# Layer norms of the second block: last tile handled as a sum of prepared parts, one-step root, centring moved to GpSimd

**Profile.** How to read it: one execution, slowest core, us unless ns; L and a number is a source line. 1 busy time by engine, 2 the same in 40 slices (tenths; PEclk the granted TensorE clock), 3 DMA queues, 4 the chain that set the end, 5 groups by cost and what they waited for, 6 DMA issues and landing times.

```text
span 1654.0 us, 27617 instructions
## 1 busy us (share of the span) xinstructions
PE 1622.1 (98%) x11068; PEld 1477.6 (89%) x11068; DVE 1241.3 (75%) x1766; ACT 972.3 (59%) x1381; POOL 309.1 (19%) x307
## 2 busy tenths in 40 slices
PE   8999999999999999999999999999999999999997
PEld 6988888898888889998999999999998888888886
DVE  5565776656567656898875554799988898898897
ACT  6556675446657634555554443555558677777675
POOL 1231552123217501143120002132110000000000
PEclk9999999999999999999999999999999999999999
DMA  8632455555235554543435544543428898988993
GB/s 289 234 115 103 168 189 194 181 199 183 110 133 198 179 202 176 177 150 114 168 119 190 176 179 178 170 154 128 179 100 340 328 352 340 340 333 330 351 342 126
DMA packets 50198, 339.76 MB, mean 205 GB/s; under 512 B 5576, under 2 KB 7840, under 8 KB 10352
## 3 DMA queue, kind: packets, MB, share of 16 engines
q1 hardware_dynamic: 47344, 328.79, 54.0%
q0 software_dynamic: 2720, 9.13, 1.8%
HBM read 336.76 MB, written 1.13 MB: 204 GB/s over the span
## 4 chain that ended last, share of the span: by engine, by line
PE 90%; DVE 4%; ACT 3%; POOL 1%; issue 1%; DMA 0%; SPq 0%; DVEq 0%; POOLq 0%; ACTq 0%
PE bank L549 12%; PE bank L523 8%; PE bank L525 8%; PE bank L524 8%; PE bank L547 7%; PE bank L981 5%; PE bank L982 5%; PE bank L983 5%; PE bank L680 3%; PE bank L682 3%; PE bank L681 3%; PE bank L1014 2%; PE bank L1013 2%; PE bank L1012 2%; DVE wl L1723 1%
## 5 line engine op out<-in xcount | busy, mean ns | idle before, releaser
L1723 DVE TENSOR_TENSOR wl<-stg,wh 128x2048 fp32r<-128x2048 f32 x310 | 712.7, 2302 | 212.0 <-ACT wh L1223 209.8
L1223 ACT ACTIVATE wh<-stg 128x2048 fp32r<-128x2048 f32 x310 | 592.6, 1912 | 180.2 <-PE bank L983 82.5
L523 PE MATMUL bank<-xx,wh 128*128 128x272 f32 (+1 forms) x778 | 225.6, 290 | 0.0
L525 PE MATMUL bank<-xx,wl 128*128 128x272 f32 (+1 forms) x778 | 223.3, 287 | 0.0
L524 PE MATMUL bank<-xx,wh 128*128 128x272 f32 (+1 forms) x778 | 223.1, 287 | 0.0
L549 PE MATMUL bank<-xx,wh 128*128 128x512 f32 x448 | 159.7, 396 | 0.0
L549 PE MATMUL bank<-H,wh 128*128 128x512 f32 x434 | 151.3, 390 | 0.0
L524 PEld LDWEIGHTS bank<-xx,wh 128*128 128x128 f32 x778 | 147.5, 190 | 0.0
L981 PE MATMUL bank<-wh,GH 128*128 128x512 f32 (+3 forms) x400 | 147.5, 369 | 0.0
L523 PEld LDWEIGHTS bank<-xx,wh 128*128 128x128 f32 x778 | 146.3, 188 | 1.1 <-issue 0.7
L982 PE MATMUL bank<-wh,GL 128*128 128x512 f32 (+3 forms) x400 | 146.5, 366 | 0.0
(11 more groups left out here) (386 smaller groups left out, 3550.7 us busy)
## 6 DMA issues: line engine op xcount, KB each, us to landing
stg<-in_w SPq DMA_DIRECT2D x310, 1024.0 KB, 4.8
BT<-bias_scratch POOLq DMA_DIRECT2D x3, 1024.0 KB, 11.4
BT<-bias_scratch POOLq DMA_DIRECT2D x1, 2048.0 KB, 12.8
BB<-bias_scratch POOLq DMA_DIRECT2D x2, 1024.0 KB, 6.3
res<-in_x SPq DMA_DIRECT2D x1, 1024.0 KB, 6.4
stg<-in_w SPq DMA_DIRECT2D x2, 512.0 KB, 7.9
BB<-bias_scratch POOLq DMA_DIRECT2D x2, 512.0 KB, 7.0
out<-res SPq DMA_DIRECT2D x4, 256.0 KB, 3.1
```

The lines of the kernel that those rows point to most:

```text
L523: pe.matmul(out, wh, xh(kt), start=kt == 0, stop=False)
L525: ins = pe.matmul(out, wl, xh(kt), start=False, stop=kt == KT - 1)
L1223: act.activation(WH[u % NW][:, :], stg[u % NS][:, :], ACT.Copy).then_inc(*m.inc("w_high", u))
L1723: vec.tensor_tensor(WL[u % NW][:, :], stg[u % NS][:, :], WH[u % NW][:, :].bitcast(F32), ALU.subtract).then_inc(*m.inc("w_low_v", u))
```

**Timings so far.**

- time, median of 3: 1657.53 us (1656.67 to 1657.79)
- span of the profiled execution: 1654.0 us
- PE busy: 1622.1 us, 98%
- DVE busy: 1241.3 us, 75%
- ACT busy: 972.3 us, 59%
- POOL busy: 309.1 us, 19%
- chain that ended last, by engine: PE 90%, DVE 4%, ACT 3%, POOL 1%, issue 1%

**Computes.**

```python
def layer_norm(x, g, b):
    xf = x.astype(jnp.float32)
    mu = jnp.mean(xf, -1, keepdims=True)
    var = jnp.mean(jnp.square(xf - mu), -1, keepdims=True)
    y = (xf - mu) * lax.rsqrt(var + LN_EPS) * g.astype(jnp.float32) + b.astype(jnp.float32)
    return y.astype(x.dtype)
...
    h = layer_norm(jnp.concatenate([meta, x], axis=1), emb_ln_g, emb_ln_b)
    for i in range(DEPTH):
        ...                                  # u = h @ w_in, attention, convolution with a norm of its own
        h = layer_norm(ALPHA * h + mix, ln1_g[i], ln1_b[i])
        f = swiglu(h, ...) if i == 0 else moe_swiglu(h, ...)
        h = layer_norm(ALPHA * h + f, ln2_g[i], ln2_b[i])
```

**Modification.** The shift is taken off the last tile ahead of its product: `XC[6] = ALPHA * RES[7] - SH` before, and after the product one addition from PSUM finishes it, from which both the square and the mean's last matmul are taken. The mean's matmul chain thus sums tile 7 less its shift, and a further matmul adds what is missing (`XC[3]`, made by ScalarE), in place of `keep_warm(1)`. The square of the mean's deviation moves from VectorE (two operations) to ScalarE (one). Ln and Exp become one `Abs_reciprocal_sqrt`, in the four norms, the convolution norms and the last norm. The eight centred tiles, before eight VectorE operations from PSUM, are made by GpSimd from `RES` and an updated `SH` in SBUF.

```diff
@@ last_sums, TensorE @@
+                w.wait_ge(*m.of("shift_7", name))
+                pe.matmul(PS[b][:, 0:T], ones, XC[:, 3, :], start=True, stop=False)
                 w.wait_ge(*m.of("res_added", (name, KD - 2)))
-                pe.matmul(PS[b][:, 0:T], ones, RS, start=True, stop=False)
+                pe.matmul(PS[b][:, 0:T], ones, RS, start=False, stop=False)
                 v, old = bank((name, "var"), ("var_out", name))
                 vacant(old)
-                keep_warm(1)
-                w.wait_ge(*m.of("res", (stage, KD - 1)))
-                pe.matmul(PS[b][:, 0:T], ones, RES[:, KD - 1, 0:T], start=False, stop=True).then_inc(*m.inc("group", (name, "mean")))
+                w.wait_ge(*m.of("last_tile", name))
+                pe.matmul(PS[b][:, 0:T], ones, XC[:, KD - 2, :], start=False, stop=True).then_inc(*m.inc("group", (name, "mean")))
@@ shifted, guess, ScalarE @@
+                    act.activation(XC[:, 3, :], bank((name, "shift"))[:, 0:T], ACT.Copy, scale=(1.0 - KD) / P).then_inc(*m.inc("shift_7", name))
                 if nt == KD - 1:
-                    act.preload_act_table_set(LOG_EXP)
+                    act.preload_act_table_set(ROOT)
+                    w.wait_ge(*m.of("last_tile", name))
+                    act.activation(SQ[:, KD - 1, :], XC[:, KD - 2, :], ACT.Square, scale=D ** -0.5).then_inc(*m.inc("shifted_sq", (name, KD - 1)))
+                    return
...
+                w.wait_ge(*m.of("group", (name, "mean")))
+                act.activation(BC[:, :], bank((name, "mean"))[:, 0:T], ACT.Square, scale=1.0 / D).then_inc(*m.inc("mean_sq", name))
                 w.wait_ge(*m.of("var_out", name))
-                act.activation(SQ[:, 3, :], SQ[:, 2, :], ACT.Ln).then_inc(*m.step("table"))
-                w.wait_ge(*m.last("table"))
-                act.activation(BC[:, :], SQ[:, 3, :], ACT.Exp, scale=-0.5).then_inc(*m.inc("guess", name))
+                act.activation(BC[:, :], SQ[:, 2, :], ACT.Abs_reciprocal_sqrt).then_inc(*m.inc("guess", name))
@@ last_norm, ScalarE (the convolution norms likewise) @@
-                act.activation(SQ[:, 6, M:T], SQ[:, 5, M:T], ACT.Ln).then_inc(*m.inc("last_guess", "log"))
-                w.wait_ge(*m.of("last_guess", "log"))
-                act.activation(BC[:, M:T], SQ[:, 6, M:T], ACT.Exp, scale=-0.5).then_inc(*m.inc("last_guess", "root"))
+                act.activation(BC[:, M:T], SQ[:, 5, M:T], ACT.Abs_reciprocal_sqrt).then_inc(*m.inc("last_guess", "root"))
@@ VectorE @@
+            def less_shift(name, scale):
+                if scale is None:
+                    ins = vec.tensor_tensor(XC[:, KD - 2, :], RES[:, KD - 1, :], SH, ALU.subtract)
+                else:
+                    ins = vec.scalar_tensor_tensor(XC[:, KD - 2, :], RES[:, KD - 1, :], scale, SH, ALU.mult, ALU.subtract)
+                ins.then_inc(*m.inc("less_shift", name))
+            def last_tile(name, part, lo):
+                w.wait_ge(*m.of("less_shift", name))
+                vec.tensor_tensor(XC[:, KD - 2, lo:T], XC[:, KD - 2, lo:T], part, ALU.add).then_inc(*m.inc("last_tile", name))
...
             def shifted_norm(name, gname, l, low):
-                def centre(kt):
-                    vec.scalar_tensor_tensor(XC[:, kt, :], mean, -1.0 / D, RES[:, kt, 0:T], ALU.mult, ALU.add).then_inc(*m.inc("centred", (name, kt)))
...
-                vec.scalar_tensor_tensor(d, mean, 1.0 / D, SH, ALU.mult, ALU.subtract).then_inc(*m.step("v_step"))
-                w.wait_ge(*m.last("v_step"))
-                vec.tensor_tensor(d, d, d, ALU.mult).then_inc(*m.step("v_step"))
-                w.wait_ge(*m.last("v_step"))
+                w.wait_ge(*m.of("mean_sq", name))
                 w.wait_ge(*m.of("group", (name, "var")))
-                vec.scalar_tensor_tensor(v, var, LN_EPS, d, ALU.add, ALU.subtract).then_inc(*m.inc("var_out", name))
-                centre(0)
-                centre(1)
+                vec.scalar_tensor_tensor(v, var, LN_EPS, BC[:, :], ALU.add, ALU.subtract).then_inc(*m.inc("var_out", name))
+                vec.scalar_tensor_tensor(SH, mean, 1.0 / D, SH, ALU.mult, ALU.add).then_inc(*m.inc("mean_out", name))
                 w.wait_ge(*m.of("guess", name))
...
                     if kt < KD:
-                        w.wait_ge(*m.of("centred", (name, kt)))
+                        w.wait_ge(*m.of("centred_p", (name, kt)))
                         vec.scalar_tensor_tensor(SQ[:, kt, :], XC[:, kt, :], small(gname, l * KD + kt), BC[:, :], ALU.mult,
                                                  ALU.mult).then_inc(*m.inc("normed_y", (name, kt)))
-                    if kt == 0:
-                        centre(2)
-                    if 2 <= kt < KD - 1:
-                        centre(kt + 1)
@@ evac_o (evac_y and evac_d likewise), VectorE @@
+                    if nt == KD - 1:
+                        last_tile(f"n1{l}", bank((f"o{l}", nt))[:, 0:T - lo], lo)
                     vec.scalar_tensor_tensor(RES[:, nt, lo:T], RES[:, nt, lo:T], ALPHA, bank((f"o{l}", nt))[:, 0:T - lo], ALU.mult,
                                              ALU.add).then_inc(*m.inc("res", (f"o{l}", nt)))
                     shifted(f"n1{l}", nt)
+                    if nt == KD - 2:
+                        w.wait_ge(*m.of("y_out", (before, KD - 1)))
+                        less_shift(f"n1{l}", ALPHA)
@@ GpSimd @@
+            def centres(stage, name):
+                w.wait_ge(*m.of("mean_out", name))
+                w.wait_ge(*m.of("res", (stage, KD - 1)))
+                w.wait_ge(*m.of("var_out", name))
+                for kt in range(KD):
+                    pool.tensor_tensor(XC[:, kt, :], RES[:, kt, :], SH, ALU.subtract).then_inc(*m.inc("centred_p", (name, kt)))
```

More of the change, by code:

```diff
@@ L162 @@
 LOG_EXP = "natural_log_exp_and_others"
+ROOT = "abs_reciprocal_sqrt_and_small"
 HUGE = 3.0e38
@@ L762, in pump @@
                     if nt == 2:
-                        b, old = bank((name, "shift"), ("shift", name))
+                        b, old = bank((name, "shift"), ("shift_7", name))
                         vacant(old)
@@ L771, in last_sums @@
             def last_sums(stage, name):
-                b, old = bank((name, "mean"), ("centred", (name, KD - 1)))
+                b, old = bank((name, "mean"), ("mean_out", name))
                 if name == "n11":
@@ L1399, in shifted @@
                     act.activation(SH, bank((name, "shift"))[:, 0:T], ACT.Copy, scale=1.0 / P).then_inc(*m.inc("shift", name))
+                    if name == "mean_e":
+                        w.wait_ge(*m.of("res", ("f1", 3)))
+                    act.activation(XC[:, 3, :], bank((name, "shift"))[:, 0:T], ACT.Copy, scale=(1.0 - KD) / P).then_inc(*m.inc("shift_7", name))
                 if nt == KD - 1:
-                    act.preload_act_table_set(LOG_EXP)
+                    act.preload_act_table_set(ROOT)
+                    w.wait_ge(*m.of("last_tile", name))
+                    act.activation(SQ[:, KD - 1, :], XC[:, KD - 2, :], ACT.Square, scale=D ** -0.5).then_inc(*m.inc("shifted_sq", (name, KD - 1)))
+                    return
                 for kt in SHIFTED.get(nt, ()):
@@ L1524, in silu @@
                     w.wait_ge(*m.of("var_out", name))
-                    act.activation(SQ[:, 5, :], SQ[:, 4, :], ACT.Ln).then_inc(*m.step("table"))
-                    w.wait_ge(*m.last("table"))
-                    act.activation(BC[:, :], SQ[:, 5, :], ACT.Exp, scale=-0.5).then_inc(*m.inc("guess", name))
+                    act.activation(BC[:, :], SQ[:, 4, :], ACT.Abs_reciprocal_sqrt).then_inc(*m.inc("guess", name))
                     sp.one_ahead()
@@ L1924, in evac_y @@
                         w.wait_ge(*m.last("scaled"))
+                        if l == 1:
+                            last_tile("mean_e", XC[:, nt, M:T], M)
                     vec.tensor_tensor(RES[:, nt, M:T], RES[:, nt, M:T], XC[:, nt, M:T], ALU.add).then_inc(*m.inc("res", (st, nt)))
@@ L1931, in evac_y @@
                         shifted("mean_e", nt)
+                        if nt == KD - 2:
+                            less_shift("mean_e", None)
                 walk(KD, 32, evac_y)
@@ L1944, in shifted @@
                     sp.hold()
+            def less_shift(name, scale):
[7 more added lines that the diff above has]
+                vec.tensor_tensor(XC[:, KD - 2, lo:T], XC[:, KD - 2, lo:T], part, ALU.add).then_inc(*m.inc("last_tile", name))
             def shifted_norm(name, gname, l, low):
-                d, v, t = SQ[:, 1, :], SQ[:, 2, :], SQ[:, 3, :]
+                v, t = SQ[:, 2, :], SQ[:, 3, :]
                 mean, var = bank((name, "mean"))[:, 0:T], bank((name, "var"))[:, 0:T]
-                def centre(kt):
-                    vec.scalar_tensor_tensor(XC[:, kt, :], mean, -1.0 / D, RES[:, kt, 0:T], ALU.mult, ALU.add).then_inc(*m.inc("centred", (name, kt)))
-                w.wait_ge(*m.last("res"))
-                w.wait_ge(*m.of("group", (name, "mean")))
```

(18 more changed lines are left out.)

**Forecast.** TensorE, busy 98% of the span, was taken as the bound, so only its waits at norms count. Gains of 0.8 to 1.2 us against 2.5 to 4 us of centring loss gave about +2.4 us: 1660.0 us, range 1656.0 to 1664.5.

**Effect.** The edit hardly moved the run time (+0.49%).

The changed kernel took 1664.65 us (1664.22 to 1666.67, 4 runs) against 1657.1 us before: ratio 1.0049, 95% interval 1.0037 to 1.0061. It is slower by about 7.5 us, just above the upper end of the range.

A forecast was written before the change was run, and what follows sets the result against it.

The forecast's parts named there:

- TensorE is the bound and the intended gains are small: Whole kernel: TensorE busy 98% of the span, only its waits at norms count; gains together 0.8 to 1.2 us.
- The last norm gained what was forecast: Last norm: the second ScalarE operation saved lies on the path only there, about 0.4 us gained.
- GpSimd's centring meets VectorE and costs more than the gains: Norms: eight GpSimd centrings run beside VectorE's Newton steps and first scalings; 2.5 to 4 us of loss.
- 0.6 to 1.1 us for each norm that feeds a product: Three norms that feed a product: loss from GpSimd's centring, 0.6 to 1.1 us on each.
- 0.7 in the norm ahead of the routing: Norm n11: loss from GpSimd's centring, 0.7 us.
- The wait per operation: Norms: if GpSimd and VectorE alternate, each Newton step waits about 0.6 us.
- a little later still: Norms: the second low tile comes a little later than the first high tile's delay; no separate size given.
- the 0.5 to 1 us that the prediction gave it: Norms: the first high tile comes some 0.5 to 1 us behind the end of the warming matmuls.
- The forecast of +2.4 us: Whole kernel: gains of 0.8 to 1.2 us against 2.5 to 4 us of loss, sum about +2.4 us.
- The other side: Norms: VectorE wins the shared access, slack behind the warming swallows the waits; gains stand alone, about 1656.3 us.

**Why the prediction had the right cause and the wrong size.**

**The main cause.** The change is 7.5 us slower (1664.65 us against 1657.1) because in each norm eight GpSimd centrings run just while VectorE, on the path to the next product, does operations that read two tensors from SBUF, the on-chip memory. The two engines alternate, one instruction each, and a VectorE operation of 0.44 to 0.50 us takes 0.88 to 1.01. With the centring alone back on VectorE and all else as changed, the kernel took 1657.06 us beside 1656.7 before, ratio 1.0001. With the centring alone moved to GpSimd in the old kernel it took 1667.16, ratio 1.0057. With VectorE centring and GpSimd subtracting constants for nobody, in two norms only, VectorE's operations stretched in the same way and it took 1666.37, of which some 3.5 us go with a lower TensorE clock that the changed kernel doesn't have: it is the meeting that costs, not a late result.

The Trainium skill (SBUF — State Buffer, "Who interferes with whom") says that a VectorE instruction with two SBUF inputs contends with a GpSimd instruction that reads SBUF; its section "Summary: rules for kernel authors" adds that the second one to issue blocks fully until the first finishes. The traces agree that the two contend: 0.44 us alone, 0.89 us when a GpSimd subtraction is in flight. They don't show a block over the whole of both: from one VectorE start to the next it is 0.9 us, while the two take 0.44 and 0.77 us alone, 1.21 together. VectorE pays about 0.45 us for each GpSimd subtraction, not 0.77.

**TensorE is the bound and the intended gains are small: right.** The prediction put them at 0.8 to 1.2 us in all. In the norm ahead of the second layer five closing sums (matmuls that finish the statistics) still stand between the product and the matmuls on constants that keep TensorE busy, 2.29 us after and 2.26 before; behind them 22 constant matmuls hold TensorE 4.91 us both times, so that a faster root and a shorter way to the last square would end in slack if nothing else were late. In the norm before the dense layer a wait of 1.55 us for GpSimd's last sum became one of 1.28 us for the last tile, since preparing that tile (1.02 us on VectorE) pushes back a weight subtraction and that pushes back the tile. The last norm gained what was forecast, about 0.4 us of ScalarE time on the path. With the centring on VectorE the sum of all this could not be measured (interval 0.9992 to 1.0011); with it on GpSimd in both, the kernel with the other parts is about 1.3 us shorter than the one without.

**GpSimd's centring meets VectorE and costs more than the gains: right.** The prediction read this from one pair of rows before, a GpSimd operation of 2.80 us instead of 0.77 beside a weight subtraction of 2.86 us, and it held.

**0.6 to 1.1 us for each norm that feeds a product: this step failed.** Measured are 2.6 us in each of the three (from the first constant matmul to the first product with the second tile 6.26, 6.25 and 6.26 us before, 8.84, 8.83 and 8.82 after), and 1.3 us instead of 0.7 in the norm ahead of the routing. The wait per operation was put too high, 0.6 us; it is about 0.45. What was wrong is the number of waits. The prediction put a price on the three Newton operations (the refinement of the inverse root) alone; it named the scalings behind them as meeting GpSimd too, but gave them no more than a second tile that comes "a little later still". In the trace GpSimd got its turn between any two VectorE operations, dependent or not: eight in a row stretched, up to the low part of the second tile. Eight times 0.45 is 3.6 us; two centrings fewer on VectorE (0.8) and one ScalarE operation fewer (0.4) give back 1.2, and 2.4 us are left, near the 2.6 measured. The wait for the high part of the first tile, 0.78 us, lay inside the 0.5 to 1 us that the prediction gave it; behind it came the 1.16 us for the low part of the second, and that is the term that was missing.

**The sum.** The three norms that feed a product lost 7.7 us together and the one ahead of the routing 1.3; the last norm gave back 0.4, the ways from one norm to the next 0.3. That leaves 8.2 us. Another 0.3 us had been lost before the first of these norms, in an execution that waited 8.0 us for its first input against 7.6; that makes the 8.5 us between the two profiled spans. The forecast of +2.4 us was a third of the measured +7.5.

**The other side.** The strongest objection was that VectorE would win the shared access and the slack of 0.75 us that the constant matmuls left in the kernel before would swallow the rest. It didn't come about: neither engine won, they took turns.

**What to carry to other kernels.**

Work moved to an idle engine is not free if its instructions contend with those of the engine on the path. Before moving a run of elementwise operations to GpSimd, list what VectorE does in the same microseconds; where those operations read two SBUF tensors, add one GpSimd turn to each of them (here about 0.45 us), independent ones too, up to the tile that the next stage waits for. Centring straight from PSUM, the matmuls' result memory, as before, or from SBUF on VectorE itself kept the kernel at 1657 us here.

**What the runs showed of the hardware.**

- In these norms the alternation is regular: eight GpSimd subtractions of 128x272 took 7.21 us, 0.90 each, against 0.77 for one alone, and a VectorE operation in between 0.88 to 1.01. VectorE's back-to-back instructions did not keep the access. It is not so everywhere: in the attention of the kernel before, a GpSimd operation of 128x144 that began at 744.11 us took 3.08 us, over the rest of one VectorE operation and the whole of the next, a weight subtraction of 2.28 us that wasn't stretched. What decides is open.
- A VectorE operation that reads one input from PSUM seems not to take part. In the changed kernel's norm before the dense layer, a GpSimd sum was held by a weight subtraction until 839.00 us and ended at 839.62; the addition from PSUM in that time took its usual 0.42 us. This is read from one place, and no run was made for it. VectorE, then GpSimd, from their timelines:

```profile
836.15 2.85 DVE L1728 TENSOR_TENSOR wl<-stg,wh 128x2048 fp32r<-128x2048 f32 x1
838.93 0.42 DVE L1968 TENSOR_TENSOR xc<-xc,bank 128x272 f32<-128x272 f32 x1
```

```profile
836.82 2.80 POOL L2576 TENSOR_TENSOR sq<-sq 128x272 f32<-128x272 f32 x1
```

- Shifting the meeting in time hardly helped: with GpSimd held back until the Newton step was done, 0.4 us of 2.6 came back in a norm, as VectorE then waited 1.04 us for the first tile.
